# State-space scan in strides of four instead of two, with the extra matrices formed in the first MLP

## The diff under test

The time axis is cut in four instead of two: a state is kept for every fourth step (64 of them), the decay is squared once more, and a "quad" of four pairs takes the place of a duo, so 8 rounds instead of 16. Each round has the same widths on VectorE's turns (512 and 256 columns), eight scans of 64 steps instead of four of 128, and four phase corrections of 64 columns instead of two of 128. TensorE forms a quad's inputs by 32 matmuls (contraction over 32 rows, 64 columns) instead of 8 of 128 columns for a duo, the outputs by 64 matmuls of 63 or 64 columns instead of 16 of 127 or 128. The direct terms between the four phases of a stride are formed for each tile in the scan (8 matmuls of 96 columns, one copy by ScalarE) and applied by 12 matmuls; before, they were formed in the attention. The input and output matrices for lags 2 and 3 are formed in the first MLP in four parts by ScalarE (128 scaled copies of 64 columns, 8 copies), GpSimd (products into padded tiles) and TensorE (32 transposes), stored to DRAM, and read back tile by tile, the last four tiles during the scan.

```diff
+            def late_turns(q):
+                for n in range(2):
+                    pe.wait_ge(s5p_pool, 6 + 4 * q + n)
+                    for j in range(4):
+                        last = pe.transpose(ps[:, slice_bank(q, n), j * P:(j + 1) * P], late_pad[n][:, j // 2, j % 2, :, :], ident[:, :])
+                    last.then_inc(s5p_ps, 1)
...
@@ TensorE, mlp
                         for tt in range(T):
                             down(mlp_down(name, i, 1), 4 * (i % 2) + 2, tt)
+                            if name == "mlp0" and tt == 0 and 2 <= i < 6:
+                                if i in (3, 4, 5):
+                                    pe.wait_ge(modb_out, 2 * i + 2)
+                                late_turns(i - 2)
...
@@ TensorE, s5
-                pe.wait_ge(s5_loaded, 64)
-                for i in range(-1, DUOS + 1):
...
+                def inputs(j):
+                    pe.wait_ge(s5_loaded[j % 4], 48 * (j // 4 + 1))
+                    for r in range(2):
+                        for step in range(STEP):
+                            for q in range(4):
+                                a = 32 * q
+                                last = pe.matmul(ps[:, 4 + q, K4 * r:K4 * (r + 1)], s5B[a:a + 32, j % 4, 3 - step, r, :],
+                                                 uT[a:a + 32, j, K4 * step:K4 * (step + 1)], start=(step == 0), stop=(step == 3))
+                    last.then_inc(bu_ps, 1)
+                inputs(0)
+                for i in range(QUADS + 1):
+                    if i < QUADS:
                         pe.wait_ge(bu_rot, i + 1)
                         s = i % 2
+                        pe.matmul(ps[:, s, :], ident[:, :], rot_a[:, s, :], start=True, stop=False)
+                        pe.matmul(ps[:, s, :], ident[:, :], rot_b[:, s, :], start=False, stop=True).then_inc(w_ps, 1)
+                        if i + 1 < QUADS:
+                            inputs(i + 1)
...
+                        for r in range(2):
+                            for q in range(4):
+                                a = 32 * q
+                                last = pe.matmul(ps[a:a + 32, 2 + i % 2, L:L + 96], s5b0[:, i % 4, r, a:a + 32],
+                                                 s5C[:, i % 4, 0:3, r, a:a + 32], start=(r == 0), stop=(r == 1))
+                        last.then_inc(s5p_ps, 1)
                     if i >= 1:
                         e = i - 1
+                        pe.wait_ge(s5t_ok, 20 + e + 1)
+                        for d in range(3):
+                            for q in range(4):
+                                a = 32 * q
+                                pe.matmul(ps[a:a + 32, 2 + e % 2, K4 * d:3 * K4], s5G[a:a + 32, e % 2, d, :], uT[a:a + 32, e, 0:K4 * (3 - d)],
+                                          start=(d == 0), stop=False)
                         pe.wait_ge(x_rot, e + 1)
+                        terms = [(r, x[:, e % 2, :]) for r in range(2) for x in (xa, xb)]
+                        for step in range(3):
+                            for n, (r, x) in enumerate(terms):
+                                for q in range(4):
+                                    a, k = 32 * q, P * q + K4 * r
+                                    pe.matmul(ps[a:a + 32, 2 + e % 2, K4 * step + 1:K4 * (step + 1)], s5C[:, e % 4, step + 1, r, a:a + 32],
+                                              x[:, k:k + K4 - 1], start=False, stop=(step == 2 and n == 3))
+                        for n, (r, x) in enumerate(terms):
+                            for q in range(4):
+                                a, k = 32 * q, P * q + K4 * r
+                                last = pe.matmul(ps[a:a + 32, 2 + e % 2, 3 * K4:L], s5C[:, e % 4, 0, r, a:a + 32],
+                                                 x[:, k:k + K4], start=(n == 0), stop=(n == 3))
                         last.then_inc(x_used, 1)
...
@@ ScalarE, mlp
+                    if name == "mlp0" and i == 1:
+                        for kept, n in zip(s5_kept, S5_FIRST):
+                            act.wait_ge(kept, n)
+                        late_loads()
+                    late = name == "mlp0" and i >= 2
+                    if late:
+                        if i == 2:
+                            act.wait_ge(pe_pass, passed(mlp_down("mlp0", 0, 0)))
+                        late_products(i - 2, 0)
                     hi(c + 4 * i + 7)
                     if name == "mlp0" and i in (3, 4, 5):
                         despread(i)
...
                     hi(c + 4 * i + 8)
+                    if late:
+                        late_products(i - 2, 1)
+                        late_copies(i - 2)
                     hi(c + 4 * i + 9)
...
+            def late_products(q, n):
+                act.wait_ge(s5a_in, 96 + 16 * q)
+                if q and n == 0:
+                    act.wait_ge(s5_kept[0], S5_FIRST[0] + 32 * q)
+                if n:
+                    act.wait_ge(s5p_pool, 8 + 4 * q)
+                for dst, k in ((late_sum[n], 2 * n), (late_other, 2 * n + 1)):
+                    for m in range(2):
+                        for i in range(4):
+                            pair = 8 * q + 4 * m + i
+                            c = slice(32 * i, 32 * i + 32)
+                            last = act.activation(dst[:, m, :, c], late_c[:, m, :, c], ACT.Copy, scale=late_v[:, k, pair:pair + 1])
+                last.then_inc(s5_prod, 1)
...
+            def late_copies(q):
+                for n in range(2):
+                    act.wait_ge(s5p_ps, 14 + 2 * q + n)
...
+                    act.activation(late_turned[n], ps[:, 4 + 2 * (q % 2) + n, :], ACT.Copy).then_inc(s5t_ok, 1)
...
@@ VectorE, s5
-                for i in range(DUOS + 1):
...
-                        for pp in range(2):
+                        for q in range(4):
                             for r in range(2):
-                                n = pp * L + r * P
-                                steps.did(dve.tensor_tensor_scan(zst[:, n:n + P], rho[:, 2 * e + pp:2 * e + pp + 1].to_broadcast([P, P]),
-                                                                 ps[:, 4 + s, n:n + P], 0.0, ALU.mult, ALU.add))
+                                n = P * q + K4 * r
+                                steps.did(dve.tensor_tensor_scan(zst[:, n:n + K4], rho[:, 4 * e + q:4 * e + q + 1].to_broadcast([P, K4]),
+                                                                 ps[:, s, n:n + K4], 0.0, ALU.mult, ALU.add))
...
@@ GpSimd
+            def late_matrices():
+                fetch(pool, 16)
+                pool.wait_ge(res_ok, 2)
...
+                for q, pieces in enumerate(((19, 20, 21), (22, 23, 24, 25), (26, 27, 28), (29, 30, 31))):
+                    for k, n in enumerate(pieces):
+                        fetch(pool, n)
+                        if k in (0, 2):
+                            late_sums(q, k // 2)
+                    if q < 3:
+                        late_pads(q + 1, 0)
+                        late_pads(q + 1, 1)
...
-            s5_phases(range(2, DUOS))
-            pool.wait_ge(x_used, DUOS)
+            for i in range(2, QUADS):
+                s5_phases([i])
+                if i < 6:
+                    s5_fetch(pool, i + 2, "B")
+                if i >= 4:
+                    s5_fetch(pool, i, "C")
+            pool.wait_ge(x_used, QUADS)
```

More of the change, by code:

```diff
@@ L41 @@
 PAIRS = 32
-DUOS = PAIRS // 2
+QUADS = PAIRS // 4
+STEP = 4
+K4 = L // STEP
 CONV = 4
@@ L1401, in feature_copy @@
                 if name == "s5":
[L1402 to L1405, removed]
+                    act.activation(dst[:, 4 * i:4 * i + 4, :].rearrange("p m (j k) -> p m j k", j=STEP)[:, :, :, 32 * tt:32 * tt + 32],
+                                   ps[:, 4 + 2 * (i % 2) + tt, :].rearrange("p (m k j) -> p m j k", m=4, j=STEP), ACT.Copy).then_inc(feat_ok, 1)
                     return
@@ L1539, in s5_matrix @@
                 if q % 4 == 3:
-                    n = (1, 3, 2)[q // 4]
+                    n, kept = ((0, 1), (4, 3), (5, 2))[q // 4]
                     act.wait_ge(s5t_ok, q + 1)
[L1542 to L1552, removed]
+                    act.dma_start(s5_store[n], stages.rearrange("p m r n -> p (m r n)")).then_inc(s5_kept[kept], 16)
@@ new lines, in late_products @@
+            def late_products(q, n):
[11 more added lines that the diff above has]
+                last.then_inc(s5_prod, 1)
+                if n and q < 3:
+                    act.wait_ge(s5_prod, 2 * q + 2)
+                    late_load(q + 1)
@@ L1634, in s5 @@
                 c = FIRST["s5"]
+                for kept, n in zip(s5_kept, S5_LAST):
+                    act.wait_ge(kept, n)
                 token_copy("s5", 0, 0, c + 1)
@@ L1665, in s5, with same_chunk @@
                 despread(7)
-                for i in range(2, DUOS):
+                def same_chunk(m):
+                    act.wait_ge(s5p_ps, 22 + m)
+                    if m >= 2:
+                        act.wait_ge(x_used, m - 1)
```

(83 more changed lines are left out.)

198 lines of the change are left out of this document (105 added, 93 removed).

## What the kernel has to compute

```python
def s5_mixer(h, w_in, log_dt, a_re, a_im, b_re, b_im, c_re, c_im, d_skip, w_glu, b_glu, w_out):
    u = h @ w_in                                         # (1, 256, 1024) -> groups of 16 channels
    dt = jnp.exp(log_dt)[:, None]
    mag = jnp.exp(lr * dt)
    ab_re, ab_im = mag * jnp.cos(li * dt), mag * jnp.sin(li * dt)     # A, complex, per state
    ...
    bb_re = coef_re * br - coef_im * bi                  # B, complex
    bb_im = coef_re * bi + coef_im * br
    bu_re = jnp.einsum('blgc,gpc->blgp', u32, bb_re)
    bu_im = jnp.einsum('blgc,gpc->blgp', u32, bb_im)
    # x[l] = A x[l-1] + (B u)[l], by an associative scan over l
    _, _, xr, xi = lax.associative_scan(combine, (a_re_t, a_im_t, bu_re, bu_im), axis=1)
    y = einsum('blgp,gcp->blgc', xr, c_re) - einsum('blgp,gcp->blgc', xi, c_im) + d * u32
    g = jax.nn.gelu(y)
    z = g * jax.nn.sigmoid(g @ w_glu + b_glu)
    return z @ w_out

def sq_relu_mlp(h, w1, b1, w2, b2):
    a = jax.nn.relu(h @ w1 + b1)
    return (a * a) @ w2 + b2
```

## Where the time went without the edit

| | us |
|---|---|
| median of 3 runs | 1722.77 (1718.48 to 1723.5) |
| the profiled execution, its own time | 1716.63 |
| its span in the profile | 1714.9 |
| granted TensorE clock, mean | 0.975 |
| PE busy | 1631.4 (95%) |
| PE weight loads (PEld) busy | 1342.3 (78%) |
| DVE busy | 1148.4 (67%) |
| ACT busy | 821.5 (48%) |
| POOL busy | 177.9 (10%) |

### One profiled run, no edit

How to read it: one execution, slowest core, us unless ns; L and a number is a source line. 1 busy time by engine, 2 the same in 40 slices (tenths; PEclk the granted TensorE clock), 3 DMA queues, 4 the chain that set the end, 5 groups by cost and what they waited for, 6 DMA issues and landing times.

```text
span 1714.9 us, 21421 instructions
## 1 busy us (share of the span) xinstructions
PE 1631.4 (95%) x8701; PEld 1342.3 (78%) x8701; DVE 1148.4 (67%) x1343; ACT 821.5 (48%) x1079; POOL 177.9 (10%) x296
## 2 busy tenths in 40 slices
PE   7889999998999999999999989999999999899998
PEld 3656798875687899878887868888788888678887
DVE  5889788888978765665447986444754556764554
ACT  3563554634344444454346855344644444754433
POOL 4520110047510300000000100000000000000000
PEclk9879999998999999999999989999999999999999
DMA  9838699761065676545654545555555655255552
GB/s 309 319 132 309 221 327 337 263 251 51 2 248 177 206 231 221 191 152 183 223 195 165 201 138 187 183 194 172 199 179 186 194 183 188 98 171 190 180 196 74
DMA packets 157387, 335.51 MB, mean 196 GB/s; under 512 B 18213, under 2 KB 58637, under 8 KB 156138
## 3 DMA queue, kind: packets, MB, share of 16 engines
q1 hardware_dynamic: 146598, 293.65, 50.3%
q0 software_dynamic: 9696, 37.29, 6.0%
q10 hardware_dynamic: 996, 3.20, 0.5%
HBM read 328.86 MB, written 6.83 MB: 196 GB/s over the span
## 4 chain that ended last, share of the span: by engine, by line
PE 73%; DVE 15%; ACT 4%; issue 4%; DMA 3%; POOL 1%; SPq 1%; DVEq 0%; ACTq 0%
PE ps L690 23%; PE ps L692 23%; PE ps L691 23%; DVE wlo L1880 3%; PE ps L781 2%; ACT whi L1307 1%; DMA operands<-in_mod_mix_w 1%; DVE work L2345 1%; DMA raw<-in_mlp_w 1%; PE ps L775 1%; DVE xlo L1885 1%; DVE mod L2311 0%; DVE B L2013 0%; DVE B L2012 0%; DMA gain_bias<-in_ln_mix_b 0%
## 5 line engine op out<-in xcount | busy, mean ns | idle before, releaser
L1880 DVE TENSOR_TENSOR wlo<-raw,whi 128x2048 fp32r<-128x2048 f32 (+2 forms) x247 | 562.2, 2290 | 250.5 <-ACT whi L1307 249.4
L1307 ACT ACTIVATE whi<-raw 128x2048 fp32r<-128x2048 f32 (+2 forms) x244 | 462.1, 1908 | 282.6 <-PE ps L692 190.1
L690 PE MATMUL ps<-whi,xhi 128*128 128x512 f32 (+2 forms) x1052 | 401.6, 382 | 18.8 <-DVE xlo L1885 17.2
L692 PE MATMUL ps<-whi,xlo 128*128 128x512 f32 (+2 forms) x1052 | 397.0, 377 | 0.0
L691 PE MATMUL ps<-wlo,xhi 128*128 128x512 f32 (+2 forms) x1052 | 396.7, 377 | 0.0
L690 PE MATMUL ps<-whi,hhi 128*128 128x512 f32 x736 | 294.1, 400 | 8.5 <-DVE wlo L1880 6.4
L691 PE MATMUL ps<-wlo,hhi 128*128 128x512 f32 x736 | 288.2, 392 | 0.0
L692 PE MATMUL ps<-whi,hlo 128*128 128x512 f32 x736 | 288.1, 391 | 0.0
L690 PEld LDWEIGHTS ps<-whi,xhi 128*128 128x128 f32 x1052 | 199.3, 189 | 57.3 <-DVE xlo L1885 20.9
L692 PEld LDWEIGHTS ps<-whi,xlo 128*128 128x128 f32 x1052 | 199.1, 189 | 36.6
L691 PEld LDWEIGHTS ps<-wlo,xhi 128*128 128x128 f32 x1052 | 199.5, 190 | 34.7
(11 more groups left out here) (393 smaller groups left out, 1651.7 us busy)
## 6 DMA issues: line engine op xcount, KB each, us to landing
raw<-in_mlp_w SPq DMA_DIRECT2D x64, 1024.0 KB, 5.8
raw<-in_ffn_w_gate SPq DMA_DIRECT2D x44, 1024.0 KB, 5.1
raw<-in_ffn_w_up SPq DMA_DIRECT2D x44, 1024.0 KB, 5.1
raw<-in_ffn_w_down SPq DMA_DIRECT2D x44, 1024.0 KB, 4.9
mod<-in_mod_ffn_w POOLq DMA_DIRECT2D x16, 1024.0 KB, 7.0
mod<-in_mod_mix_w POOLq DMA_DIRECT2D x12, 1024.0 KB, 6.4
operands<-in_mod_mix_w SPq DMA_DIRECT2D x8, 1024.0 KB, 8.9
raw<-in_lru_w_in SPq DMA_DIRECT2D x8, 1024.0 KB, 5.2
```

The lines of the kernel that those rows point to most:

```text
L690: pe.matmul(o, lh, rh, start=start, stop=False)
L692: return pe.matmul(o, ll, rh, start=False, stop=stop)
L1307: act.activation(whi[:, c % SPL, 0:n], raw[:, c % RAW, 0:n], ACT.Copy).then_inc(hi_done, 1)
L1880: dve.tensor_tensor(wlo[:, c % RAW, 0:n], raw[:, c % RAW, 0:n], whi[:, c % SPL, 0:n].bitcast(F32), ALU.subtract).then_inc(lo_done, 1)
```

## Expected

The prediction took TensorE to bound the first MLP and perhaps the new scan, which VectorE bound before. 1722.8 us less 20 for the scan, plus 5 for TensorE's first-MLP work and 4 for stalls, gave 1712 us, range 1697 to 1730.

## Measured

The kernel now needs 2.0% more time.

The changed kernel took 1757.0 us (median of 4, 1747.0 to 1760.4) against 1722.2 us before: slower, ratio 1.0196 with a 95% interval of 1.015 to 1.0242. The profiled execution took 1760.42 us and has a span of 1758.8 us, 43.9 us more than the one before.

The account below looks back on a forecast made before the run.

Parts of the forecast that it names:

- the gain of the scan: In the scan: eight quads at 8.4 us, 67 to 69 us in all against 88 us before, 20 us saved.
- TensorE binds the first MLP: In the first MLP: TensorE is 99% busy, so whatever work it gets there counts in full.
- 4 us for stalls: In the first MLP: 4 us added for stalls of other engines' work that reach TensorE.
- the 9 us of the sum for late work: In the first MLP: 5 us net of TensorE work (7 us less 2 us) and 4 us for stalls.
- The transposes: In the first MLP on TensorE: eight groups of four at 0.87 us, 7 us, counted in full.
- The 2 us for direct terms no longer formed in the attention: Ahead of the scan: 2 us of TensorE work saved, set against the 7 us of transposes.
- a scaled copy of 64 columns costs 0.21 us: In the first MLP: ScalarE gets 128 small copies at 0.21 us or more, 27 us, where it is 57% busy.
- The quad: In the scan: 8.4 us each; VectorE needs about 6.4 us, TensorE 7 to 10 us and may come to bind.
- 5.3 us a duo: In the scan before the change: 88 us for 16 duos, given as 5.3 us each, bound by VectorE.
- The way to a slower kernel that the forecast named: First MLP: GpSimd and ScalarE delay four late iterations by 5 us each; with slow quads about 1739 us; slower 0.21.
- a quad held at 10 us by TensorE: In the scan: TensorE takes 10 us a quad, the second part of the way to about 1739 us.

## Looking back

### Why the prediction was wrong

The forecast was 1712 us, faster, in a range to 1730 us; the kernel took 1757 us, slower by 2.0%. **The main cause is the forming of the matrices for lags 2 and 3 in the first MLP (the late work): it made that stage 28.7 us longer (182.8 to 211.5 us). With that work and its traffic taken out, the stage is back at 182.6 us.** (That kernel also left out the transfers inside the scan, which come behind that stage.) The other cause is that the gain of the scan did not come: 3.4 us instead of 20, and the parts ahead of it and behind it grew by 7.4 and 3.2 us. Against the forecast this second cause weighs more: the scan stood in the sum with 20 us saved, and its stage took 7.3 us more (161.2 to 168.5 us), a miss of 27 us; the late work stood there with 9 us and cost 28.7, a miss of 20 us.

- **That TensorE binds the first MLP, so that only what TensorE gets counts in full, with 4 us for stalls.** This step failed; the 9 us of the sum for late work (7 us of transposes less 2 us saved earlier, and the 4 us) were 28.7 us. TensorE was busy for all of the 160 us looked at, so its load looked like the whole limit. But VectorE was busy for 141.9 us of them and the weight transfers took 0.85 of the engines' time, and of ScalarE's waits 39.0 us were for weights. The transposes, the only part that the forecast charged to TensorE, took only 4.4 us. A copy out of PSUM that TensorE needed was put at the end of a row of work on two in-order engines. GpSimd's padded products took 63 us there and ScalarE's 128 scaled copies 31.4 us. TensorE waited 14.8 us for the copies out of PSUM, in four waits, and was idle for 18 us of the 160. The 2 us for direct terms no longer formed in the attention don't show: the part ahead of the MLP took 1.6 us more, in a range of 8 us between kernels with the same program there.
- **Why no single part explains it.** Without GpSimd's products the stage was 3.2 us shorter, without ScalarE's copies 3.0 us, with the PSUM copy moved ahead 4.3 us. Without both products and scaled copies it was 17.0 us shorter: each hid the other. The single effects of 3 and 4 us, from one execution each, can be chance; the 17.0 us are too large for that. Traffic can cost time too once the work is gone: with none of the work, but 4 MB of copies from DRAM to DRAM, the stage took 192.8 us, against 182.6 us without them. But with all the work in place, leaving out the 4 MB of stores brought 2.1 us (210.5 to 208.4 us, both without the transfers inside the scan). How the last 12 us of the run without products and scaled copies divide between traffic, transposes and sums was not measured apart.
- **That a scaled copy of 64 columns costs 0.21 us.** It took 0.335 us, and sixteen took 3.9 us, so 0.245 us each from start to start. The estimate of 27 us was close to the 31.4 us measured; that it would cost hardly anything because ScalarE was 57% busy was wrong. Much of ScalarE's idle time was time in which it waited for the next weights, and it must be there when they land.
- **The quad (one of the eight rounds of the new scan).** The sum had 8.4 us for a quad and 67 to 69 us for the scan, bound by TensorE. An undisturbed quad took 7.0 us on TensorE, and with the new scan alone (no late work, no transfers inside the scan, and the high part of one weight chunk formed earlier) the scan took 67.3 us, 20 us less than before, or 8.4 us a quad. TensorE was busy for 61.3 of these 67.3 us, VectorE for 46.1. So the size and the engine that binds were right, with some luck: 8.4 us is an average of quads of 7.0 us at full clock and of first rounds at a granted clock of 0.50, which the sum did not name. (The forecast's 5.3 us a duo don't fit its own 88 us for 16, which are 5.5 each; the saving of 20 us goes by the 88.) What was left out is that GpSimd forms the phases and also issues the transfers of the next tiles, each behind a wait for TensorE. In the changed kernel VectorE waited 19.9 us for phases, and without the transfers the scan fell from 84.0 to 71.6 us. VectorE also waited 7.4 us in the first round for ScalarE's high part of a weight chunk, in front of which ScalarE itself waited 3.7 us for the direct terms. With that part moved ahead, and the late work gone, the scan took 67.3 us; what the move alone brought was not measured.
- **What lies around the scan had no term in the sum.** Eight phases instead of four must be done ahead of the first turn, and a phase of 64 columns takes 1.57 us on GpSimd where one of 128 took 1.87. GpSimd's start took 18.5 us instead of 13.4, which are 5.1 of the 7.4 us by which the first turn came later. The other 2.3 us lie at the first quad's inputs, for which VectorE waits and which took 3.69 us at a granted clock of 0.50:

```profile
428.36 3.69 PE L1148 MATMUL ps<-work,mod 32*128 32x64 f32 x64 [0.73 <-issue]
```

Another 3.2 us were lost behind the last tile. With the new scan alone, 7.4 and 3.0 us of the 20 us were given back in this way. Its S5 stage was 9.7 us shorter than before, yet its total was the same (0.9985, interval 0.9965 to 1.0005): in its profile 6.0 us more were lost ahead of that stage, and why is open.
- **The way to a slower kernel that the forecast named** had the right place, GpSimd and ScalarE in the late iterations at 5 us each: it was 7 us each. Its other half, a quad held at 10 us by TensorE, did not happen: an undisturbed quad took 7.0 us, and most of the way to the 10.5 us on average came from GpSimd, as the 12.4 us show by which the scan fell without the transfers.

In the timelines GpSimd's instructions are also far longer beside VectorE than alone. The clearest case is ahead of the scan, an instruction that takes 0.32 us otherwise:

```profile
423.11 0.24 POOL L2820 TENSOR_SCALAR mod<-mod 128x64 f32<-128x64 f32 x1
423.45 4.50 POOL L2648 TENSOR_SCALAR mod<-mod,small 128x64 f32<-128x64 f32 x1
428.03 0.32 POOL L2649 TENSOR_TENSOR mod<-mod 128x64 f32<-128x64 f32 x1
```

VectorE at that time runs two low parts of weights:

```profile
423.35 4.49 DVE L1971 TENSOR_TENSOR wlo<-raw,whi 128x2048 fp32r<-128x2048 f32 x2 [3.48 <-ACT whi L1346]
```

GpSimd's instruction ends 0.1 us behind VectorE's pair. The Trainium skill (SBUF — State Buffer, Terms) says of the port pair that VectorE and GpSimd share that it is held exclusively for a full instruction and that the loser fully blocks; this trace agrees, with 4.50 us against 0.32 us. In the first MLP the padded products averaged 0.91 and 0.96 us where single ones took 0.40, and VectorE's 93 instructions in 190 to 350 us took 128.7 us, and 121.8 us with the padded products left out. No run here took this contention away by itself, so how much of the 28.7 us it makes is open.

### What to carry to other kernels

A stage in which one engine is 100% busy can still be made longer by work on the others. Before putting work beside it, follow its in-order queues: ask what each new wait stands in front of, and whether the engine's idle time is really a wait for something that must be served at once. Where several queues have little slack, taking one cause away can show almost nothing, as here 3 us and 3 us where both together were 17 us; take two away together before calling either harmless. A shorter loop gives its full gain only if the setup ahead of it and the queue that feeds it (here phases and transfers on one engine) shrink with it.

### What the runs showed of the hardware

- 64 instructions with a contraction over 32 rows and 64 columns, in four row groups, took 2.01 us (31 ns each), against 1.16 us for 16 of 128 columns in two groups (72 ns each). 96 instructions with 32 output rows and 63 columns took 1.53 us, 16 ns each. In the first two rounds of the kernel with the new scan alone, behind 6.3 us and more of idle time, the same 64 took 3.69 us. The granted clock from 400 to 415 us there was 0.50, the lower of the two levels (1.2 and 2.4 GHz), and over the whole scan 0.87.
- A GpSimd instruction on 128x64 elements takes 0.24 to 0.33 us undisturbed, and one on 128x128 0.29 to 0.47 us: halving the columns took a sixth off a phase of four.
